# Storing and loading the residual by 128 tokens, two shared PSUM banks for transposes, and a new order of work

### What is the reference?

```python
# per batch element: 4096 tokens x 1024
h = x
h = h + pool_mixer(rmsnorm(h))                  # causal windows 2, 4, 8, 16, then 4 x (256 x 256)
h = h + swiglu(rmsnorm(h), w_gu, w_down)        # inner width 2816
h = h + sigmoid(rmsnorm(h) @ ple_gate_w[0]) * (p[0] @ ple_w[0])
k, v = shared_kv(h)                             # 4 heads of 64
q = rope(rmsnorm(rmsnorm(h) @ w_q))             # 16 heads of 64
h = h + sliding_sink_attention(q, k, v) @ w_o   # window 128
h = h + moe_swiglu(rmsnorm(h))                  # top 2 of 8 experts, inner width 1024
h = h + sigmoid(rmsnorm(h) @ ple_gate_w[1]) * (p[1] @ ple_w[1])
```

### Which lines change?

Five things are done.

1. The store of the residual (`hst`) is a unit of each part of 128 tokens and comes right behind that part's last projection; it was one unit of 512 tokens behind the fourth part. The load of `x` is cut in four in the same way, each with its own signals.
2. The place of each of these loads in SyncE's list is now taken from the planner's estimates: where the store has had 10 us. The planner lets the first work on `x` of a part begin 24 us behind the store of that part (22 us behind the one store before).
3. The transposes and attention's sums (`pv`) had two PSUM banks: TA for those of the dense layer, TB for those of attention, each reused at once. Now all take turns in two banks: a unit waits for the one two before it.
4. The estimates in `WORK` are new, and so are the four constants that pace the chains.
5. The order is made anew with all this.

```diff
         yield ("oproj", m, b, 0)
         yield ("oproj", m, b, 1)
+        yield ("hst", m, b)
         yield from normed("B", m, "f1", b)
         if b >= 1:
             yield ("tr", "B", m, "f1", b - 1)
-    yield ("hst", m)
     yield ("tr", "B", m, "f1", NSUB - 1)
...
-    "tr": (0.7, [("dve", 0.9)], [("act", 1.1)], "T"),
+    "tr": (0.5, [("dve", 0.85)], [("act", 1.1)], "T"),
-    "pool_d": (1.4, [], [("act", 1.1)], "A"),
-    "pool_y": (1.2, [], [("dve", 1.3)], "A"),
+    "pool_d": (0.95, [], [("act", 1.1)], "A"),
+    "pool_y": (0.95, [], [("dve", 1.3)], "A"),
-    "rope": (0.0, [], [("act", 0.7), ("dve", 3.2)], None),
+    "rope": (0.0, [], [("act", 0.6), ("dve", 3.9)], None),
-    "route": (1.0, [], [("dve", 4.0)], "B"),
+    "route": (1.7, [], [("dve", 5.0)], "B"),
...
-            return [(("hst", m - 3), 22.0), (("tr", "B", m - 3, "f1", NSUB - 1), 5.0)] if m >= 3 else []
+            return [(("hst", m - 3, s), X_LAG), (("tr", "B", m - 3, "f1", s), X_LAG - 8.0)] if m >= 3 else []
...
-QKV_DUE, ATT_DUE, FRONT_DUE, BACKLOG = 0.35, 0.6, 0.8, 2.0
+X_LAG = 24.0
+QKV_DUE, ATT_DUE, FRONT_DUE, BACKLOG = 0.2, 0.8, 0.3, 1.0
...
-    banks = {"A": [0.0, 0.0], "B": [0.0, 0.0], "TA": [0.0], "TB": [0.0]}
+    banks = {"A": [0.0, 0.0], "B": [0.0, 0.0], "T": [0.0, 0.0]}
...
+def stored(m, s):
+    done = max(END_A[("hst", m, s)] + 10.0, END_A[("tr", "B", m, "f1", s)])
+    return max(AT[("tr", "B", m, "f1", s)], min((i for i, u in enumerate(ORDER_A) if END_A[u] >= done), default=len(ORDER_A)))
...
-        out.append((AT[("tr", "B", m - 3, "f1", NSUB - 1)] if m >= 3 else -1, -12 + m, ("x", m)))
+        for s in range(NSUB):
+            out.append((stored(m - 3, s) if m >= 3 else -1, -20 + NSUB * m + s, ("x", m, s)))
...
-                        sp.wait_ge(*h_st[m % 3].by(m - 3))
-                        sp.wait_ge(*u_new["B"].by(("tr", "B", m - 3, "f1", NSUB - 1)))
-                    sp.dma_start(out=hT[m % 3][:], in_=x_d[m * TM:(m + 1) * TM, :].rearrange("(s p) d -> p s d", p=128)).then_inc(*x_in[m % 3].tick(m))
+                        sp.wait_ge(*h_st[m % 3][s].by((m - 3, s)))
+                        sp.wait_ge(*u_new["B"].by(("tr", "B", m - 3, "f1", s)))
+                    r0 = m * TM + s * 128
+                    sp.dma_start(out=hT[m % 3][:, s, :], in_=x_d[r0:r0 + 128, :]).then_inc(*x_in[m % 3][s].tick((m, s)))
...
-            def t_bank(k, un):
-                n = T_POS[k][un]
-                if n >= 1:
-                    old = T_LIST[k][n - 1]
-                    pe.wait_ge(*(qk_T if old[0] in ("ktr", "qtr") else o_new if old[0] == "pv" else uT_new[k]).by(old))
-                return psT[k]
+            def t_bank(un):
+                n = T_POS[un]
+                if n >= 2:
+                    old = T_LIST[n - 2]
+                    pe.wait_ge(*(qk_T if old[0] in ("ktr", "qtr") else o_new if old[0] == "pv" else uT_new).by(old))
+                return psT[n % 2]
```

More of the change, by code:

```diff
@@ L175 @@
 WORK = {
-    "sq": (0.0, [], [("act", 1.25)], None),
-    "norm": (0.0, [], [("pool", 0.9)], None),
-    "tr": (0.7, [("dve", 0.9)], [("act", 1.1)], "T"),
+    "sq": (0.0, [], [("act", 1.3)], None),
+    "norm": (0.0, [], [("pool", 1.1)], None),
+    "tr": (0.5, [("dve", 0.85)], [("act", 1.1)], "T"),
     "pool_u": (0.0, [], [("dve", 0.8)], None),
-    "pool_d": (1.4, [], [("act", 1.1)], "A"),
-    "pool_y": (1.2, [], [("dve", 1.3)], "A"),
[L182 to L188, removed]
-    "rope": (0.0, [], [("act", 0.7), ("dve", 3.2)], None),
[L190 to L195, removed]
+    "pool_d": (0.95, [], [("act", 1.1)], "A"),
+    "pool_y": (0.95, [], [("dve", 1.3)], "A"),
+    "upa": (1.75, [], [("act", 0.6)], None),
+    "up": (1.75, [], [("dve", 1.5)], "A"),
+    "downa": (1.75, [], [], None),
+    "down": (1.75, [], [("dve", 1.3)], "A"),
+    "ple": (2.2, [], [("act", 0.6), ("dve", 1.5)], "A"),
+    "kv": (1.75, [], [("act", 0.85)], "B"),
+    "q": (1.75, [], [("act", 0.65)], "B"),
+    "rope": (0.0, [], [("act", 0.6), ("dve", 3.9)], None),
+    "ktr": (0.15, [], [("act", 0.45)], "T"),
+    "qtr": (0.5, [], [("act", 1.1)], "T"),
+    "score": (0.45, [], [("act", 1.35), ("dve", 0.8)], "B2"),
+    "pv": (0.35, [], [("dve", 1.1)], "T"),
+    "otr": (0.5, [], [("act", 1.1)], "T"),
+    "oproj": (1.75, [], [("dve", 0.8)], "B"),
     "hst": (0.0, [], [], None),
-    "route": (1.0, [], [("dve", 4.0)], "B"),
-    "pos": (0.5, [], [("dve", 3.0)], "B"),
+    "route": (1.7, [], [("dve", 5.0)], "B"),
+    "pos": (1.3, [], [("dve", 3.0)], "B"),
 }
@@ L261, in inputs_of @@
     if kind == "hst":
-        return [(("oproj", u[1], NSUB - 1, 1), 0.1)]
+        return [(("oproj", u[1], u[2], 1), 0.1)]
     if kind == "route":
@@ L289, in phase_a @@
     free = {"pe": 0.0, "act": 0.0, "dve": 0.0, "pool": 0.0}
-    banks = {"A": [0.0, 0.0], "B": [0.0, 0.0], "TA": [0.0], "TB": [0.0]}
+    banks = {"A": [0.0, 0.0], "B": [0.0, 0.0], "T": [0.0, 0.0]}
     def bank_of(u):
[L293 to L296, removed]
+        return WORK[u[0]][3]
     def begin(u):
@@ L346, in phase_a @@
         at[k] += 1
-    return order
+    return order, end
 def phase_b():
@@ L382, in phase_c @@
             yield ("cple", t, 1)
-ORDER_A = phase_a()
+ORDER_A, END_A = phase_a()
 ORDER_B = list(phase_b())
@@ L416, with fills_t, uT_of @@
 TR_POS = {u: i for v in TR_LIST.values() for i, u in enumerate(v)}
-def t_bank_of(u):
+def fills_t(u):
+    return u[0] in ("tr", "tr2", "ctr", "ktr", "qtr", "otr", "pv")
+T_LIST = [v for v in ORDER if fills_t(v)]
+T_POS = {u: i for i, u in enumerate(T_LIST)}
+def uT_of(u):
     if u[0] == "tr":
         return "A" if u[1] in "FE" else "B"
[L422 to L430, removed]
+    return "AB"[u[1] % 2]
 SCORE_LIST = [v for v in ORDER if v[0] == "score"]
@@ L672, in build @@
         uidx = rta[:, NBLK * 11:NBLK * 15].bitcast(I32).rearrange("p (a b) -> p a b", b=NSUB)
-        psT = {k: st.enter_context(nc.psum_tensor("psT" + k, [128, 1024], BF16)) for k in "AB"}
+        psT = [st.enter_context(nc.psum_tensor("psT%d" % i, [128, 1024], BF16)) for i in range(2)]
         psA = [st.enter_context(nc.psum_tensor("psA%d" % i, [128, 2, 512], F32)) for i in range(2)]
@@ L682, in build @@
         mslot_in = [signal("mslot_in%d" % i, 16) for i in range(NMS)]
-        x_in = [signal("x_in%d" % i, 16) for i in range(3)]
+        x_in = [[signal("x_in%d%d" % (i, s), 16) for s in range(NSUB)] for i in range(3)]
         cs_in = signal("cs_in", 16)
         p_in = [signal("p_in%d" % i, 16) for i in range(2)]
-        h_st = [signal("h_st%d" % i, 16) for i in range(3)]
+        h_st = [[signal("h_st%d%d" % (i, s), 16) for s in range(NSUB)] for i in range(3)]
         list_set = signal("list_set", 16)
@@ L696, in build @@
         out_st = [signal("out_st%d" % i, 16) for i in range(8)]
-        t_done = {k: signal("t_done" + k) for k in "AB"}
+        t_done = signal("t_done")
         half_done = signal("half_done")
@@ L704, in build @@
         sq_done = {k: signal("sq_done" + k) for k in "PFENBC"}
-        uT_new = {k: signal("uT_new" + k) for k in "AB"}
+        uT_new = signal("uT_new")
         dT_out = signal("dT_out")
@@ L830, in sync_program @@
                 if load[0] == "x":
-                    m = load[1]
-                    if m == 1:
+                    _, m, s = load
+                    if m == 1 and s == 0:
                         sp.wait_ge(*setup_dve.by("wpool"))
                     if m >= 3:
-                        sp.wait_ge(*h_st[m % 3].by(m - 3))
-                        sp.wait_ge(*u_new["B"].by(("tr", "B", m - 3, "f1", NSUB - 1)))
-                    sp.dma_start(out=hT[m % 3][:], in_=x_d[m * TM:(m + 1) * TM, :].rearrange("(s p) d -> p s d", p=128)).then_inc(*x_in[m % 3].tick(m))
+                        sp.wait_ge(*h_st[m % 3][s].by((m - 3, s)))
+                        sp.wait_ge(*u_new["B"].by(("tr", "B", m - 3, "f1", s)))
+                    r0 = m * TM + s * 128
+                    sp.dma_start(out=hT[m % 3][:, s, :], in_=x_d[r0:r0 + 128, :]).then_inc(*x_in[m % 3][s].tick((m, s)))
                 elif load[0] == "ring":
@@ L884, in tile_in @@
                     for s in range(NSUB - 2, NSUB):
-                        sp.wait_ge(*t_done["AB"[s % 2]].by(("tr2", NBLK - 1, s)))
+                        sp.wait_ge(*t_done.by(("tr2", NBLK - 1, s)))
                     for m in range(NM - 3, NM):
-                        sp.wait_ge(*h_st[m % 3].by(m))
+                        for s in range(NSUB):
+                            sp.wait_ge(*h_st[m % 3][s].by((m, s)))
                 elif t < 8:
@@ L974, in pool_program @@
                 elif un[0] == "hst":
-                    m = un[1]
-                    pool.wait_ge(*h_new.by(("oproj", m, NSUB - 1, 1)))
-                    pool.dma_start(out=s_h[m * TM:(m + 1) * TM, :].rearrange("(s p) d -> p s d", p=128), in_=hT[m % 3][:]).then_inc(*h_st[m % 3].tick(m))
+                    _, m, s = un
+                    pool.wait_ge(*h_new.by(("oproj", m, s, 1)))
```

(29 more changed lines are left out.)

67 lines of the change are left out of this document (32 added, 35 removed).

### Where does the old version spend its time?

How to read it: one execution, slowest core, us unless ns; L and a number is a source line. 1 busy time by engine, 2 the same in 40 slices (tenths; PEclk the granted TensorE clock), 3 DMA queues, 4 the chain that set the end, 5 groups by cost and what they waited for, 6 DMA issues and landing times.

```text
span 4320.5 us, 51170 instructions; the slowest of 8 cores (4215.0 to 4320.5 us)
## 1 busy us (share of the span) xinstructions
PE 3013.2 (70%) x16180; PEld 1435.5 (33%) x16180; DVE 1609.8 (37%) x2764; ACT 1322.7 (31%) x1983; POOL 912.1 (21%) x1215
## 2 busy tenths in 40 slices
PE   0006877648649638778649687543999999999666
PEld 0003333323324324334324333221444444444232
DVE  2112353425425434444436454432222222222465
ACT  2221231422322323341423322331232323232354
POOL 0110020122111121121122111222333333332122
PEclk9998989779869779889779898665999999999899
DMA  8997447296446177456174332101666656665585
GB/s 269 327 297 155 122 105 172 73 99 153 118 61 190 61 121 155 106 125 174 59 111 129 83 115 89 49 21 65 253 227 211 228 210 229 209 229 207 185 259 201
DMA packets 210486, 675.49 MB, mean 156 GB/s; under 512 B 37280, under 2 KB 91936, under 8 KB 187168
## 3 DMA queue, kind: packets, MB, share of 16 engines
q1 hardware_dynamic: 145200, 344.94, 29.2%
q0 software_dynamic: 65024, 327.27, 27.2%
HBM read 608.67 MB, written 168.48 MB: 180 GB/s over the span
## 4 chain that ended last, share of the span: by engine, by line
PE 56%; DMA 15%; issue 8%; DVE 7%; ACT 6%; POOL 4%; another core or an unknown queue 3%; DVEq 1%; SPq 0%; ACTq 0%; POOLq 0%
PE psA L1314 7%; PE psA L1298 7%; PE psA L1301 7%; PE psA L1161 6%; PE psA L1138 5%; PE psA L1144 5%; PE psA L1339 3%; PE psB L1253 3%; DMA sb_ringA<-s_down 3%; PE psB L1201 2%; PE psA L1178 2%; POOL sb_rq L973 2%; DMA sb_ringA<-w_gu 2%; DMA sb_h<-x 2%
## 5 line engine op out<-in xcount | busy, mean ns | idle before, releaser
L1583 DVE SCALAR_TENSOR_TENSOR sb_th<-sb_th,psA 128x512 f32<-128x512 f32 x360 | 247.3, 687 | 1027.0 <-PE psA L1301 714.2
L1416 ACT ACTIVATE sb_th<-psA 128x512 f32<-128x512 f32 x488 | 291.5, 598 | 1044.8 <-PE psA L1138 486.5
L1161 PE MATMUL psA<-sb_ringA,sb_hm 128*128 128x512 bf16 x1408 | 347.3, 403 | 91.3 <-DMA sb_ringA<-s_down 61.2
L1138 PE MATMUL psA<-sb_uTA,sb_ringA 128*128 128x512 bf16 x1408 | 342.2, 387 | 65.4 <-DMA sb_ringA<-s_gu 27.6
L1144 PE MATMUL psA<-sb_uTA,sb_ringA 128*128 128x512 bf16 x1408 | 333.1, 379 | 0.0
L1394 ACT ACTIVATE sb_sqb<-sb_h 128x1024 bf16<-128x1024 f32 x160 | 168.9, 1056 | 437.5 <-DMA sb_h<-x 215.0
L1588 DVE SCALAR_TENSOR_TENSOR sb_hm<-psA,sb_th 128x512 bf16<-128x512 f32 x360 | 249.1, 692 | 38.6 <-DVE sb_th L1583 1.4
L1161 PEld LDWEIGHTS psA<-sb_ringA,sb_hm 128*128 128x128 bf16 x1408 | 139.1, 102 | 270.7 <-issue 137.4
L1138 PEld LDWEIGHTS psA<-sb_uTA,sb_ringA 128*128 128x128 bf16 x1408 | 134.6, 99 | 238.6 <-issue 94.7
L1104 PE MATMUL psA<-sb_poolA,sb_upool 128*128 128x128 bf16 x8 | 1.0, 305 | 301.3 <-DVE sb_upool L1554 301.3
L1594 DVE TENSOR_TENSOR sb_h<-sb_h,psA 128x1024 f32<-128x1024 f32 x96 | 116.5, 1218 | 201.9 <-PE psA L1161 201.9
(11 more groups left out here) (245 smaller groups left out, 5275.1 us busy)
## 6 DMA issues: line engine op xcount, KB each, us to landing
sb_ringA<-s_gu SPq DMA_DIRECT2D x176, 512.0 KB, 7.0
s_we<-we POOLq DMA_DIRECT2D x48, 1024.0 KB, 14.4
sb_ringA<-s_down SPq DMA_DIRECT2D x88, 512.0 KB, 7.4
sb_ringA<-w_gu SPq DMA_DIRECT2D x22, 1024.0 KB, 17.1
sb_h<-x SPq DMA_DIRECT2D x8, 2048.0 KB, 27.7
sb_ringB<-s_q SPq DMA_DIRECT2D x16, 1024.0 KB
sb_ringA<-s_pg SPq DMA_DIRECT2D x32, 512.0 KB, 4.2
sb_ringB<-s_o SPq DMA_DIRECT2D x16, 1024.0 KB
```

The costliest lines, as they stand in the source:

```text
L1138: ins = pe.matmul(ps[:, 0, :], lhsT=buf[:, kc * 256:kc * 256 + 128], rhs=uT["A"][:, kc, :], start=(kc == 0), stop=(kc == 7))
L1161: ins = pe.matmul(ps[:, half, :], lhsT=hm[:, chunk(m, g, j) % NHM, s * 128:(s + 1) * 128], rhs=buf[:, c0:c0 + 512], start=(j == 0), stop=( ...
L1416: act.activation(out=th[n % 2][:], in_=psA[A_SLOTS[un] % 2][:, 0, :], func=AF.Tanh, scale=0.5).then_inc(*th_new.tick(un))
L1583: dve.scalar_tensor_tensor(out=th[n % 2][:], in0=th[n % 2][:], scalar=1.0, in1=ps[:, 1, :], op0=ALU.add, op1=ALU.mult).then_inc(*mm_new.ti ...
```

### How fast was the old version?

| | |
|---|---|
| time, median of 3 runs | 4364.19 us |
| lowest and highest run | 4300.92 and 4647.58 us |
| profiled execution, its own time | 4321.53 us |
| its span on the slowest core | 4320.5 us |
| spans of the 8 cores | 4215.0 to 4320.5 us |
| TensorE (PE) matmul busy | 3013.2 us (70%) |
| VectorE (DVE) busy | 1609.8 us (37%) |
| ScalarE (ACT) busy | 1322.7 us (31%) |
| GpSimd (POOL) busy | 912.1 us (21%) |
| PE busy in 300 to 2400 us, phase A | 1461.8 of 2100 us (sum of seven stretches) |
| granted TensorE clock, core of the span | 0.877 of full speed |

### What did the forecast say?

TensorE was taken to bound phase A (about 2470 us), busy some 70% of it. Savings of 165, 30 and 15 us less 15 us added gave 195 us off 4321 us, so 4125 us, range 4020 to 4235 us.

### What happened to the run time?

The kernel now needs 1.0% more time.

The changed kernel took 4366.87 us (median of 20 runs), the kernel before 4314.70 us (median of 20 runs). The ratio is 1.0104, with a 95% interval of 1.0074 to 1.0134: 1% slower, where 4125 us was forecast. In some runs the clock of cores 0 to 3 or of cores 4 to 7 falls and the time is some per cent longer; the ratios leave these runs out, the medians hold them, and of the last experiment, where cores 4 to 7 were slow in every run, only cores 0 to 3 are used.

The account below looks back on a forecast made before the run.

Parts of the forecast that it names:

- The change takes these stalls away, 165 of 191 us: Phase A: TensorE's stalls while ScalarE waits for newly loaded x, 191 us together, vanish almost whole; 165 us taken off.
- The load took 57.5 us for 2 MB, by proportion 14 us for a quarter: Phase A, load of x: the last load, a quarter the size, takes 14 us instead of 57.5, behind a planned 24 us.
- The alternating banks free 30 of 57.9 us: Phase A: attention's sums no longer wait for the bank just used, 57.9 us; 30 counted, as VectorE's chain still paces them.
- The refitted order and pacing may trim 15 us: Phase A: other TensorE waits, such as 75.1 us for VectorE's normalized tiles, may shrink; 15 us counted.
- Added: more blocking places in SyncE's queue, 15 us: SyncE's queue, phase A: four times as many transfers and more blocking ahead of weight loads (already costing 61.2 us) add 15 us.
- the case for the other side: SyncE waits before late stores, late weight loads starve the main chain: about 4310 us; chances within 2% 0.07, slower 0.03.

Follow-up runs that it names:

- the last experiment: The kernel before the change with GpSimd's list writes issued behind phase A; on cores 0 to 3 phase A ended at 2751 us, spans averaged 4172 us.

### Why was the prediction wrong?

The prediction was 4125 us by a sum of 195 us saved; measured was 4366.87 us, 1.04% more than before.

**The main cause.** Once a block every core writes its token lists with eight indirect DMAs of 4-byte numbers. Behind them the DMA engines of most cores drop to 20 to 60 GB/s for some 20 to 60 us while they count as busy; this stretch is called the outage here. Before the change it fell on the 2 MB load of x on four of eight cores. The change moved x out of the way, and then TensorE waited for weights on all eight: of 233 us a core for the dense layer's weights 162 us lie in the outage or in the 60 us behind it, where the late weight loads share the engines with the casts of the experts' weights (before: 44 of 101 us). With the list writes moved behind phase A the changed kernel took 4112.28 us (one run) instead of 4366.87 us, its waits for weights fell from 271 to 85 us a core, and in the kernel before the x wait of a stalled core fell from 170.6 to 12.2 us with the load itself untouched. That the outage goes with these writes, and the x stall with it, is shown; by what mechanism they slow other transfers is not. How much of the 255 us is owed to the outage alone is not separated either, since GpSimd's waits for the routing, 88.7 us on core 0, left phase A by the same edit.

**"The change takes these stalls away, 165 of 191 us."** This is the step that failed. The stalls did go (from 215.0 to 16.8 us on the slowest core, from 103 to 12 us on the mean of the cores, over the whole span), and TensorE's waits that ScalarE ended fell by 89 us a core. Their worth did not arrive, since slow transfers then held up another load: waits for weights rose from 117 to 271 us a core. It needs no new order: with the store and load of x split by 128 tokens while the order of the kernel before was otherwise kept unit for unit, the x waits were 9 us, the waits for weights 183 us and the time 1.010 of the kernel before. In that version, though, most of the added waits lie away from the outage, so what makes its weights late stays open. A second fault lay in reading the slowest core alone. Four cores had 7 to 12 us of x waits, and one of them had a span of 4278.8 us against the slowest's 4320.5 us, so only 42 us could be won before a core without the stall set the end.

**"The load took 57.5 us for 2 MB, by proportion 14 us for a quarter."** The quarter took 5.1 us (median). The size was never the reason: cores 0, 3, 4 and 6 loaded the 2 MB in 8.1 to 8.4 us (median), since their loads met no outage.

**"The alternating banks free 30 of 57.9 us."** The wait of attention's sums for the bank just used is gone from the list, and one of 37.3 us for the masked probabilities stands in its place. With the banks shared on top of the split, on the old estimates, phase A ended at 3123 us instead of 3091 us. Since every edit of the planner makes the order anew, this pair does not separate the banks from the order, and what the banks alone are worth stays open.

**"The refitted order and pacing may trim 15 us."** Much too small. With the split and the banks but the old estimates and pacing phase A ended at 3123 us, with the new ones at 2957 us: 166 us. They repaired most of what the new order of the split had lost: the split alone, order made anew, took 1.040 of the kernel before. Why that order lost so much stays open; its outage, 141 us a core, was no longer than before the change.

**"Added: more blocking places in SyncE's queue, 15 us", and the case for the other side.** The side was named, at a chance of 0.10 for no gain of over 2%: SyncE stands before the stores, the weights come late, 4310 us. The weights did come late, by 154 us a core more. But SyncE stood before stores for 15 us a core after the change and 98 us before it, and its 253.2 us before the last readers of x delay nothing, by the order of the list. The term was mis-sized tenfold and had the wrong cause.

**The casts.** GpSimd's 48 casts of 1 MB don't start an outage, but those issued in one are sent right behind it, beside the weights. With the casts behind phase A the changed kernel ended that phase at 2760 us instead of 2957 us though the outage stayed (209 us a core), and the waits for weights fell from 271 to 80 us; with the casts spread evenly over phase A the waits were 250 us and the time 0.9939 of the kernel before. So the weights' stall is the outage and the casts together, and either one taken away frees most of it.

### What carries over to other kernels?

When many cores run the same program, a stall behind a load has to be asked what slowed the load: compare DMA share with GB/s in that stretch, on several cores. Where, as here, a high share goes with a fifth of the usual rate, the transfers themselves are slow, and moving the load that happens to wait can hand the stall to the next one; look at what else is issued at that moment, small scattered writes above all, and move that first. And where a planner makes the order anew at each edit, test a change in the frozen old order too: here the same split took 1.010 of the time in the old order and 1.040 in a new one.

### What did the runs show of the hardware?

- 64 indirect writes of 128 numbers of 4 bytes on each of eight cores, 32 KB a core, cost the changed kernel some 250 us of 4367 us as they were placed, GpSimd's waits in front of them included (one run without them in phase A). In an outage a 4 KB packet took 1 to 6 us instead of 0.2 us. The Trainium skill, page "DMA: Bandwidth & Descriptors", section "Specifications", says that transfers under 512 B make the DMA engines read, modify and write; that fits writes of 4 bytes, but no run here shows that this is how they slow the others.
- The writes alone don't make other packets slow for long. Those of the seventh block (from 2741 us on core 3) brought no outage in the changed kernel, and little else was sent there: core 3 moved 1 GB/s from 2740 to 2800 us.
- How far the outage reaches is not settled. It reached cores of all four pairs in the same stage, but all of them write lists there. The page "HBM Reference" of the Trainium skill, section "Specifications (TRN2)", has the two cores of a domain share its bandwidth. The slow loads of x in the kernel before fit a contention within such a pair: a load took 19 to 58 us only where the neighbour (0 and 1, 2 and 3, 4 and 5, 6 and 7) had begun its list writes, in 15 of 20 loads, and 8 to 9 us in 20 of 20 loads where it had not. Whether it lies in the memory or on the way to it stays open.
- The outage differs between kernels, and not by how much the cores are in step: 143 us a core in the kernel before, whose cores end phase A within 116 us of each other, 206 us in the changed one (within 57 us), and 141 us with the split alone (within 23 us). What sets its length stays open.
- A cast's packets of 32 KB took some 4 us each (median on core 3 of the changed kernel, 2.6 to 4.7 us the middle half) and 17 us (median) in the outage of 1144 to 1200 us. While they filled over 0.7 of that core's DMA time outside outages, its weight loads got 18 GB/s (median of slices of 4 us), against 262 GB/s in busy slices without casts.
